# Convolution layers: weight sums of the next tile one by one in VectorE's order, gate times convolution on GpSimd

## What was changed

The four sums of a tile are issued one at a time, between the operations of the tile before it, where they stood together after the second product for `xcb`. The first and the second sum come before the third now, and TensorE waits for each sum ahead of the product that reads it. The multiplication of gate and convolution (`finish_y`, which VectorE did one tile later) becomes `gate_conv` on GpSimd, in the order of its loads.

```diff
@@ tensor_program
-                        e.wait_ge(wsum_vec, 4 * b_tile(s, j))
+                        sums = 4 * (b_tile(s, j) - 1)
...
                         def m5(u):
                             bank_for((s, "e", u, j))
+                            e.wait_ge(wsum_vec, sums + 1)
                             product("e", u, S[:, 0], hsum[0], True)
 
                         def m6(u):
                             wait_emptied((s, "a1", u, j))
+                            e.wait_ge(wsum_vec, sums + 2)
                             product("b1", u, S[:, 1], hsum[1], False)
...
                             wait_emptied((s, "b1", u, j))
+                            e.wait_ge(wsum_vec, sums + 3)
                             product("b2", u, S[:, 2], hsum[2], False)
 
                         def m3(u):
+                            e.wait_ge(wsum_vec, sums + 4)
                             product("c", u, S[:, 3], hq[1][1], False)
@@ vector_program
+            def weight_sum(sx, j, i):
+                n = 4 * (b_tile(sx, j) - 1)
                 slot, m, _ = N.tile[sx, "b", j]
                 W, S = quarters(wbuf[slot]), quarters(wsum[j % 2])
...
+                if i == 0:
+                    e.wait_ge(w_in[slot][0], m)
+                    e.tensor_tensor(out=S[:, 0], in0=W[:, Q21], in1=W[:, Q22], op=ALU.add).then_inc(wsum_vec, 1)
+                elif i == 1:
+                    e.wait_ge(wsum_vec, n + 1)
+                    e.tensor_tensor(out=S[:, 1], in0=S[:, 0], in1=W[:, Q11], op=ALU.subtract).then_inc(wsum_vec, 1)
+                elif i == 2:
+                    e.tensor_tensor(out=S[:, 2], in0=W[:, Q11], in1=W[:, Q21], op=ALU.subtract).then_inc(wsum_vec, 1)
+                else:
+                    e.wait_ge(wsum_vec, n + 2)
+                    e.tensor_tensor(out=S[:, 3], in0=W[:, Q12], in1=S[:, 1], op=ALU.subtract).then_inc(wsum_vec, 1)
...
-                    def finish_y(j):
-                        e.wait_ge(conv_done, b_tile(s, j))
-                        wait_emptied((s, "b3", 1, j))
-                        e.wait_ge(gate1_done, b_tile(s, j))
-                        e.tensor_tensor(out=y_sb[:, j, :], in0=gate[:, :], in1=conv[:, :], op=ALU.mult).then_inc(y_done, 1)
...
+                        more = j < KI - 1
                         seed_c(0, j)
-                        if j:
-                            finish_y(j - 1)
+                        if more:
+                            weight_sum(s, j + 1, 0)
                         seed_c(1, j)
                         output_22(0, j)
+                        if more:
+                            weight_sum(s, j + 1, 1)
...
                         output_22(1, j)
+                        if more:
+                            weight_sum(s, j + 1, 2)
...
-                        if j < KI - 1:
-                            weight_sums(s, j + 1)
+                        if more:
+                            weight_sum(s, j + 1, 3)
...
-                    finish_y(KI - 1)
@@ gpsimd_program
+            def gate_conv(s, j):
+                e.wait_ge(conv_done, b_tile(s, j))
+                e.wait_ge(gate1_done, b_tile(s, j))
+                b, n = N.psum[s, "b3", 1, j]
+                e.wait_ge(emptied[b], n)
+                e.tensor_tensor(out=y_sb[:, j, :], in0=gate[:, :], in1=conv[:, :], op=ALU.mult).then_inc(y_done, 1)
...
                         load((s, "b", j), base + j)
+                        if j > 2:
+                            gate_conv(s, j - 3)
...
                     load((s, "o", dp), ob + dp)
+                    if dp < 3 and not is_a(s):
+                        gate_conv(s, KI - 3 + dp)
```

More of the change, by code:

```diff
@@ L752, in wait_emptied @@
                 e.wait_ge(emptied[b], n)
-            def weight_sums(sx, j):
-                n = b_tile(sx, j)
+            def weight_sum(sx, j, i):
+                n = 4 * (b_tile(sx, j) - 1)
                 slot, m, _ = N.tile[sx, "b", j]
                 W, S = quarters(wbuf[slot]), quarters(wsum[j % 2])
[L758 to L764, removed]
+                if i == 0:
[9 more added lines that the diff above has]
+                    e.tensor_tensor(out=S[:, 3], in0=W[:, Q12], in1=S[:, 1], op=ALU.subtract).then_inc(wsum_vec, 1)
             def hidden_sums(sx, i):
@@ L927, in vector_program @@
                             if not is_a(s + 1) and (k, tb) == (7, 0):
-                                weight_sums(s + 1, 0)
+                                for i in range(4):
+                                    weight_sum(s + 1, 0, i)
                             for _ in range(2):
```

## What the kernel has to compute

```python
def mixer_b(h, w_in, w_conv, w_out):
    s = h.shape[1]
    bg, cg, xs, z = jnp.split(h @ w_in, 4, axis=-1)      # each (b, s, D_INNER)
    xc = cg * xs
    xp = jnp.pad(xc, ((0, 0), (CONV_W - 1, 0), (0, 0)))  # left pad: causal
    conv = w_conv[0] * xp[:, 0:s, :]
    for k in range(1, CONV_W):
        conv = conv + w_conv[k] * xp[:, k:k + s, :]
    y = bg * conv * jax.nn.silu(z)
    return y @ w_out

# each layer: x = x + mixer(rmsnorm(x, norm_g[i])); then rmsnorm(x, final_g)
# BATCH 8, SEQ 2048, D_MODEL 1024, D_INNER 2048, CONV_W 3, DEPTH 4
```

## The kernel as it stood

| what | value |
|---|---|
| time, median of 3 (lowest to highest) | 2125.26 us (2124.93 to 2127.11) |
| profiled execution: time; span of its slowest core | 2128.24 us; 2126.4 us |
| TensorE matmul busy | 1972.1 us (93%) |
| VectorE busy | 1332.1 us (63%) |
| ScalarE busy | 722.7 us (34%) |
| GpSimd busy | 84.7 us (4%) |
| granted TensorE clock, 484 to 690 us (mixer B) | 0.96 |
| granted TensorE clock, 1000 to 1210 us (mixer A) | 0.99 |
| VectorE busy, 484 to 690 us | 154.69 of 206.00 us |

### One profiled run, no edit

How to read it: one execution, slowest core, us unless ns; L and a number is a source line. 1 busy time by engine, 2 the same in 40 slices (tenths; PEclk the granted TensorE clock), 3 DMA queues, 4 the chain that set the end, 5 groups by cost and what they waited for, 6 DMA issues and landing times.

```text
span 2126.4 us, 28955 instructions; the slowest of 8 cores (2116.8 to 2126.4 us)
## 1 busy us (share of the span) xinstructions
PE 1972.1 (93%) x9305; PEld 913.5 (43%) x9484; DVE 1332.1 (63%) x1845; ACT 722.7 (34%) x1358; POOL 84.7 (4%) x164
## 2 busy tenths in 40 slices
PE   8999999998888998888999999999988889888898
PEld 4444444443333443333444444444433334333346
DVE  3375416667777767777605661366677777688875
ACT  6522361114333233333162115411333332433332
POOL 0000000000000000000000000000000000000000
PEclk9999999999999999999999999999999999999999
DMA  8744443453443443434444434443444434445463
GB/s 177 163 70 70 80 80 64 76 99 66 74 73 67 80 72 68 78 61 80 72 75 73 78 67 74 80 73 67 80 70 69 80 60 80 79 80 82 84 113 99
DMA packets 40496, 171.88 MB, mean 81 GB/s; under 512 B 3104, under 2 KB 19616, under 8 KB 23712
## 3 DMA queue, kind: packets, MB, share of 16 engines
q0 software_dynamic: 23040, 151.01, 42.8%
q1 hardware_dynamic: 17312, 19.03, 2.8%
HBM read 312.63 MB, written 8.39 MB: 151 GB/s over the span
## 4 chain that ended last, share of the span: by engine, by line
PE 85%; DVE 7%; issue 5%; DMA 1%; ACT 1%; DVEq 0%; ACTq 0%; POOLq 0%
PE bank L464 34%; PE bank L438 21%; PE bank L529 15%; PE bank L347 10%; PE bank L522 2%; DVE v_sb L764 2%; DVE v_sb L762 2%; DVE v_sb L759 2%; PE bank L561 2%; PE bank L448 1%; DMA wslot<-wt 1%; PE bank L554 0%; DVE xcb L895 0%; PE bank L369 0%; DVE v_sb L760 0%
## 5 line engine op out<-in xcount | busy, mean ns | idle before, releaser
L438 PE MATMUL bank<-hT,wslot 128*128 128x512 bf16 x1996 | 456.3, 379 | 2.8
L464 PE MATMUL bank<-hT,wslot 128*128 128x512 bf16 x1000 | 280.8, 402 | 129.4 <-DVE v_sb L764 127.7
L464 PE MATMUL bank<-v_sb 128*128 128x512 bf16 x1508 | 391.5, 395 | 1.8 <-issue 0.4
L529 PE MATMUL bank<-y_sb,wslot 128*128 128x512 bf16 x1540 | 338.1, 379 | 1.5
L438 PEld LDWEIGHTS bank<-hT,wslot 128*128 128x128 bf16 x2048 | 195.1, 98 | 212.7 <-issue 0.3
L464 PEld LDWEIGHTS bank<-v_sb 128*128 128x128 bf16 x1536 | 154.9, 101 | 196.6 <-issue 29.0
L529 PEld LDWEIGHTS bank<-y_sb,wslot 128*128 128x128 bf16 x1568 | 153.4, 98 | 185.0
L464 PEld LDWEIGHTS bank<-hT,wslot 128*128 128x128 bf16 x1024 | 100.3, 102 | 278.2 <-issue 184.6
L672 ACT ACTIVATE gate<-bank 128x512 f32<-128x512 f32 x128 | 76.4, 597 | 363.0 <-PE bank L438 349.7
L844 DVE TENSOR_TENSOR gate<-bank,gate 128x512 f32<-128x512 f32 x128 | 88.5, 691 | 151.4 <-PE bank L438 144.6
L600 ACT ACTIVATE sq<-x_sb 128x512 f32<-128x512 f32 (+1 forms) x126 | 77.7, 616 | 297.9 <-DVE x_sb L923 272.2
(11 more groups left out here) (85 smaller groups left out, 2033.8 us busy)
## 6 DMA issues: line engine op xcount, KB each, us to landing
wslot<-wt POOLq DMA_DIRECT2D x127, 1024.0 KB, 9.9
wslot<-wt POOLq DMA_DIRECT2D x32, 512.0 KB, 9.1
x_sb<-x SPq DMA_DIRECT2D x8, 1024.0 KB, 16.4
out<-x_sb SPq DMA_DIRECT2D x9, 512.0 KB, 11.2
out<-x_sb SPq DMA_DIRECT2D x14, 256.0 KB, 2.2
wsb_sb<-wsb SPq DMA_DIRECT2D x2, 1024.0 KB, 9.4
v_sb<-wt POOLq DMA_DIRECT2D x1, 1024.0 KB, 18.8
cst_sb<-cst SPq DMA_DIRECT2D x1, 148.0 KB, 9.2
```

The lines of the kernel that those rows point to most:

```text
L438: i = e.matmul(banks[b][:, :], lhsT=W[:, jj, mi, k, :], rhs=hT[:, k, t0:t0 + TB], start=(k == 0), stop=(k == KD - 1))
L464: i = e.matmul(banks[b][:, :], lhsT=left[:, u, k, :], rhs=right[:, k, :], start=(fresh and k == 0), stop=(k == 3), skip_group_check=True)
L529: i = e.matmul(banks[b][:, :], lhsT=W[:, dd, c, :], rhs=y_sb[:, c, tb * TB:(tb + 1) * TB], start=(c == 0), stop=(c == KI - 1))
```

## On the chip

The kernel now needs 7.7% less time.

The kernel after takes 1961.66 us (median of 4; lowest 1960.44) against 2125.1 us: a ratio of 0.9229, 95% interval 0.9211 to 0.9247, 163 us less. In some executions here the clock of part of the chip was held down, in all four of the kernel with only the multiplication moved (median 2297.94 us), and where that would blur a number, the lowest times or the spans of cores with the usual clock are given instead.

What follows compares the result with a forecast made beforehand. The prediction took TensorE to bound the kernel: 2125 - 128 (wait) - 30 (clock) + 13 (VectorE held up) + 8 (stage ends) = 1988 us; with less contention, likeliest 1980 us, range 1957 to 2022.

Steps and rivals of the forecast that it cites:

- The direction: Whole kernel: the change makes it faster, chance 0.93; same 0.02, slower 0.05.
- the wait: Convolution layers: TensorE's stop at each weight tile for the fourth weight sum goes, 127.7 us in 64 waits.
- the reason given for VectorE: Mixer B tiles: without the 1.216 us gate multiplication VectorE needs 10.8 us a tile, under TensorE's 12.2 us.
- the terms of cost: GpSimd holding up VectorE, 0.2 us a tile, 13 us; last products at four stage ends, 2 us each, 8 us.
- the clock: Four convolution stages: granted clock 0.96 against 0.99 costs some 30 us, a loss that mostly goes with the wait.
- The fourth sum is ready before the tile begins: Tile start: with sums begun right after the first seed, the fourth is ready beforehand, so the 1.99 us wait goes.
- this contention: GpSimd's multiplication may hold up VectorE's operations with two SBUF operands, using 1.2 to 2 us of its 1.4 us slack.

## Afterwards

### Why the prediction was right, and which of its reasons were not

The prediction said 1980 us, 1957 to 2022 us; it is 1961.66 us. The direction, the wait and the range were right, the reason given for VectorE was wrong, and the terms of cost were too large. The wait and the clock were taken a little low and the costs too high; all three errors point the same way, so the time lies 18 us below the forecast, near the lower end of the range. That it lies in the range does not bear out the move to GpSimd: without it the kernel was faster still.

**The main cause is the order of the sums and of the waits for them, not the load of VectorE.** Before, VectorE issued the four weight sums of the next tile in one block late in a tile, and TensorE waited for all four at the start of the next: 1.99 us in each of 64 tiles. With the sums spread and each waited for by itself, and the gate multiplication left on VectorE, the kernel took 1955.1 us, all of the gain and 6.6 us more. With the multiplication moved to GpSimd alone the wait stayed at 128.0 us, and the cores that were granted the clock of before took 2119 to 2120 us, no less than before, though VectorE was lighter: its wait for TensorE before its seeds (the first additions of a tile) grew from 120.3 to 171.0 us. Either half of the order brought most of the gain, and with either the granted clock came up to 0.997 to 0.999: with TensorE waiting for each sum where it is read, and the sums still in one block, the kernel took 1995.3 us; with the sums spread, and TensorE still waiting for all four, 1986.4 us. The two halves work on two paths. Sums in one block push the last tap back, so that the next tile's seed is late (31.2 us of waits were left with the split wait alone); one wait for all four makes the tile start wait for the fourth (24.1 us left with the spread sums alone).

**"The fourth sum is ready before the tile begins" was wrong.** In the kernel after it ends at 594.77 us, 0.17 us after the first matmul of its tile (594.60). Spreading the sums alone cut the waits from 127.7 to 24.1 us; waiting for each sum by itself took the rest, since the product that reads the fourth starts only at 602.37 us.

**The wait was sized a little low.** The prediction took the 127.7 us of idle time that the profile shows. A tile went from 14.24 to 12.09 us, by 2.15 us, so that 64 tiles give 138 us. The other 0.16 us are no idle time in the profile: a matmul lasts 379 ns and the next starts 216 ns after it, and a stop loses that overlap as well.

**The clock was right and about right in size.** The prediction took 30 us from the granted clock (0.96 against 0.99). With the wait filled by extra matmuls the granted clock was 0.998, matmuls had a mean of 379 ns instead of 402 and 395, and the time fell by 34 to 38 us with no wait taken away. So it was the standing still that brought TensorE to its lower level (1.2 GHz) in part of the tiles, and a stop of 2 us cost more than 2 us.

**"The multiplication leaves VectorE, so VectorE has room" was wrong.** GpSimd took 2.345 us for the multiplication, about the twice 1.216 us that was forecast. But VectorE's first sum has both operands in SBUF and runs beside it; it took 1915 ns instead of 681, 79 us in all, for 78 us of multiplications that went. VectorE was busy for 1320.4 us with the multiplication on GpSimd and 1318.4 us with it back on VectorE. The prediction named this contention as a possible 1.2 to 2 us a tile, and 1.23 us is what it was; it did not see that this cancels the relief. The Trainium skill (SBUF — State Buffer, "Who interferes with whom") has the rule: a VectorE instruction with two SBUF inputs contends with a GpSimd instruction that reads SBUF, and the order of issue decides which of them is blocked. The trace agrees: the first sum ended 0.54 to 0.56 us after GpSimd's operation whether it started 0.25 us into it (last stage), 1.01 us (a tile of an earlier stage) or 1.43 us (with one wait for all four sums), while the seed, with one operand in PSUM, kept its 0.70 us.

**VectorE needed no relief.** The durations of its operations in a tile add up to about 12.05 us with the multiplication, which looks like no room at all beside a tile of 12.09 us. But back to back an operation of 0.69 us starts 0.60 us after the one before it, so that a tile's work takes about 11.2 us (an estimate from the starts in the timeline with the multiplication back on VectorE), and VectorE still waited 39.5 us there in all for TensorE before its seeds.

**The terms of cost.** The prediction allowed 13 us (0.2 us a tile) for VectorE being held up by GpSimd; that did not reach TensorE in the first three mixer B stages, where VectorE had the slack. It allowed 8 us for the last multiplications at the ends of the four stages; these were 1.8 us of waits. Where the move did cost was the last stage, in which VectorE also scales finished outputs. TensorE's stops there, in the timeline of core 2 of the kernel after:

```profile
1737.60 1.02 PE L464 MATMUL bank<-v_sb 128*128 128x512 bf16 x4 [0.17 <-issue]
1750.01 1.02 PE L464 MATMUL bank<-v_sb 128*128 128x512 bf16 x4 [0.16 <-issue]
1762.42 1.02 PE L464 MATMUL bank<-v_sb 128*128 128x512 bf16 x4 [0.17 <-issue]
...
1836.95 1.02 PE L464 MATMUL bank<-v_sb 128*128 128x512 bf16 x4 [0.20 <-DVE bank L874]
```

12.42 us a tile instead of 12.09, twelve times: 4 us; on the same core with the multiplication on VectorE no such stop is there. The product that stops here is the one that waits for the second seed; that the seed is late because of the longer first sum is read from the order of VectorE's operations, not from a run that changes it there.

**The sum by what was measured:** 2125 - 138 (waits) - 34 (clock) = 1953 us, beside the 1955.1 us of the kernel with the multiplication on VectorE; plus 4 us in the last stage and about 2 us at the ends of stages = 1959 us, beside 1961.66 us. The 2 to 3 us that are left are not explained.

### What to carry to other kernels

When an engine waits for the last of a batch of small results, first ask where the batch stands in the producer's order and whether each consumer can wait for its own part; that alone was worth about 170 us here (2125.1 to 1955.1 us, the clock that came back included), and the load of the producer did not have to change. Before work is moved to GpSimd, look at which VectorE operations with two SBUF operands will run beside it: here they gave back all that was moved. A stop of TensorE costs its idle time and, by the tiles here, a further 0.16 us of lost overlap; stops of 2 us in tile after tile brought the lower clock as well.

### What the hardware showed that was not expected

- GpSimd's multiplication of 128 x 1024 fp32 took 2345 ns and VectorE's 1216 ns, 1.93 times. (The Trainium skill, GPSIMD Engine Reference, "Performance versus the Vector engine", has 1.96 times for an addition twice as long; the trace agrees.)
- With stops of 1.99 us in tiles of 14.24 us, matmuls came at half clock after part of the stops, and the granted clock over the profiled kernel was 0.979 to 0.983; with stops of about 0.4 to 0.5 us in nearly every tile (each half of the order alone) it was 0.997 to 0.999.
